# One decay-row matmul on a full 128-row stationary, and the sample-state rounds as two 32-row tiles, in a hybrid decoder step

## The edit

The decay row takes `ones_top` as its stationary, 128 rows with ones above and zeros below, and all 128 rows of `cs_rhs`. A round takes samples r and r + 4 in place of 2r and 2r + 1, each from the 32 token rows that hold its half of the samples, and writes into the two banks of `psLE` in place of the two halves of `psA`. The wait for `n_free` moves behind the matmuls that write `psA`.

```diff
+        ones_top = ss("ones_top", [P, P], F32R)
...
             if n:
                 pe.wait_ge(m_ready, n)
-            rounds = G * 4 + max(s - 2, 0)
-            if rounds:
-                pe.wait_ge(n_free, rounds)
             if G and s == 1:
                 pe.wait_ge(gt_ready, 2 * G)
             pe.matmul(psA[0:m, 384:384 + m], bg[:, at], cg[:, at], start=True, stop=True)
...
             pe.wait_ge(rb_ready, n + 1)
+            rounds = G * 4 + max(s - 2, 0)
+            if rounds:
+                pe.wait_ge(n_free, rounds)
             if c > 0:
                 if s == 2:
                     pe.wait_ge(ysb_ready, G + 1)
-                pe.matmul(per_head(psE[:, 0:GH * m]), cs_lhs[0:64, 0:P], cs_rhs[0:64, :, 0:m], start=True, stop=True)
+                pe.matmul(per_head(psE[:, 0:GH * m]), ones_top[:], cs_rhs[:, :, 0:m], start=True, stop=True)
...
-            for b in (2 * r, 2 * r + 1):
-                mm = pe.matmul(psA[:, (b % 2) * 256:(b % 2) * 256 + 256], bm[:, b, :], xds[:], start=True, stop=True)
+            for half in range(2):
+                rows = slice(half * 32, half * 32 + 32)
+                mm = pe.matmul(psLE[:, half, 0:256], bm[rows, half * 4 + r, :], xds[rows, :], start=True, stop=True)
             mm.then_inc(n_full, 1)
...
-            for b in (2 * r, 2 * r + 1):
+            for b in (r, r + 4):
                 at = (CH + b) * HEADS + G * GH
...
-            sv = st_in[:, 2 * r:2 * r + 2, :].rearrange("p b q -> p (b q)")
-            dve.tensor_tensor(sv, sv, psA[:], ALU.add).then_inc(n_free, 1)
+            sv = st_in[:].rearrange("p (f r) q -> p f r q", f=2)[:, :, r, :]
+            dve.tensor_tensor(sv, sv, psLE[:, :, 0:256], ALU.add).then_inc(n_free, 1)
...
+            dve.tensor_copy(ones_top[0:64, :], ones[0:64, :])
+            dve.tensor_scalar(ones_top[64:P, :], ones[64:P, :], 0.0, None, ALU.mult)
```

## What the kernel has to compute

```python
cs = jnp.cumsum((dt * a).reshape(b, c, chunk, h), axis=2)
seg = cs[:, :, :, None, :] - cs[:, :, None, :, :]
lmat = jnp.exp(jnp.where(causal[None, None, :, :, None], seg, -jnp.inf))
...
decay_to_end = jnp.exp(cs[:, :, -1:, :] - cs).reshape(b, c, chunk, g, r)
states = jnp.einsum("bcjgn,bcjgrp->bcgrpn", bc, decay_to_end[..., None] * xdt)
def step(s, inp):
    st, dec = inp
    return s * dec[..., None, None] + st, s
...
y_off = jnp.einsum("bcign,bcgrpn->bcigrp", cc, s_start) * jnp.exp(cs).reshape(b, c, chunk, g, r)[..., None]
```

## Baseline

| what | value |
|---|---|
| time, median of 3 runs (range) | 1978.54 us (1977.06 to 1978.57) |
| the profiled execution: its time, its span | 1980.75 us, 1979.1 us |
| busy share of the span: TensorE, VectorE, ScalarE, GpSimd | 91%, 48%, 29%, 49% |
| chain that ended last | TensorE 67%, VectorE 16% of the span |
| 300 to 400 us, in the mixer: TensorE, VectorE, ScalarE, GpSimd busy | 98.53, 68.14, 48.63, 38.20 us |
| granted TensorE clock there, share of full | 0.98 |
| L507, the rounds: 128 records for 64 matmuls | 36.1 us busy |
| L446, the decay row: 24 records of 512 columns, 8 of 256 | 11.9 and 3.1 us busy |

### Its profile

One profiled execution on the slowest core, in us unless ns is written; L12 is line 12 of the kernel. 1 busy time (PEld: TensorE's weight loads), 2 busy tenths in 40 slices (PEclk: granted clock), 3 DMA queues, 4 the chain that ended last, 5 costly groups with the idle time before them and its releaser, 6 DMA issues.

```text
span 1979.1 us, 36913 instructions
## 1 busy us (share of the span) xinstructions
PE 1793.9 (91%) x13854; PEld 1631.7 (82%) x13854; DVE 946.7 (48%) x1621; ACT 575.5 (29%) x1561; POOL 974.7 (49%) x1153
## 2 busy tenths in 40 slices
PE   3899999999999998997998778999797989999976
PEld 3888888899888997874767777779796989999975
DVE  6766567623674224663652401211226762674554
ACT  3344544423443102553441111320103220120111
POOL 3543333454433564222553594226564766777764
PEclk9999999999999999998999799999898999999988
DMA  4113221223213232113984144522321222222212
GB/s 145 57 54 99 97 91 54 88 76 110 89 54 99 97 93 78 33 33 125 313 283 186 55 128 152 210 75 85 122 69 49 74 75 85 75 76 83 85 54 97
DMA packets 52758, 198.01 MB, mean 100 GB/s; under 512 B 6305, under 2 KB 7330, under 8 KB 48802
## 3 DMA queue, kind: packets, MB, share of 16 engines
q1 hardware_dynamic: 40466, 130.57, 21.2%
q10 hardware_dynamic: 7056, 49.03, 6.5%
q0 software_dynamic: 5120, 16.78, 2.4%
HBM read 180.43 MB, written 15.92 MB: 99 GB/s over the span
## 4 chain that ended last, share of the span: by engine, by line
PE 67%; DVE 16%; DMA 5%; issue 5%; ACT 4%; POOL 2%; DVEq 1%; ACTq 0%; POOLq 0%; PEldq 0%; SPq 0%; PEld 0%
PE dps L220 49%; DVE fout L2167 4%; DMA pages<-kv_pages_dram 2%; DMA w_raw<-wstream_dram 2%; POOL w_lo L2269 1%; DVE fout L2165 1%; PE psA L507 1%; PE psLE L1539 1%; DVE fg L2173 1%; PE psY L1297 1%; PE psY L521 1%; PE psY L458 1%; PE psY L475 1%; DVE fa L2177 1%; PE psLE L448 1%
## 5 line engine op out<-in xcount | busy, mean ns | idle before, releaser
L2269 POOL TENSOR_TENSOR w_lo<-w_raw,w_hi 128x256 fp32r<-128x256 f32 x868 | 696.9, 833 | 18.1
L2265 POOL TENSOR_SCALAR w_hi<-w_raw 128x1024 fp32r<-128x1024 f32 x217 | 243.0, 1120 | 867.5 <-PE dps L220 853.4
L220 PE MATMUL dps<-xn_hi,w_hi 128*128 128x288 f32 x2320 | 519.7, 306 | 52.2 <-DVE xn_lo L309 20.0
L220 PE MATMUL dps<-xn_lo,w_hi 128*128 128x288 f32 x2320 | 504.5, 300 | 0.0
L220 PE MATMUL dps<-xn_hi,w_lo 128*128 128x288 f32 x2320 | 503.9, 299 | 0.0
L220 PEld LDWEIGHTS dps<-xn_hi,w_hi 128*128 128x128 f32 x2320 | 382.6, 193 | 88.0 <-issue 67.3
L220 PEld LDWEIGHTS dps<-xn_lo,w_hi 128*128 128x128 f32 x2320 | 382.4, 193 | 0.0
L220 PEld LDWEIGHTS dps<-xn_hi,w_lo 128*128 128x128 f32 x2320 | 381.0, 192 | 0.0
L220 PE MATMUL dps<-y_hi,w_hi 128*128 128x288 f32 (+1 forms) x992 | 227.3, 300 | 31.7 <-DVE y_lo L2181 15.0
L220 PE MATMUL dps<-y_lo,w_hi 128*128 128x288 f32 (+1 forms) x992 | 223.3, 296 | 0.0
L220 PE MATMUL dps<-y_hi,w_lo 128*128 128x288 f32 (+1 forms) x992 | 223.2, 296 | 0.0
(11 more groups left out here) (341 smaller groups left out, 2183.9 us busy)
## 6 DMA issues: line engine op xcount, KB each, us to landing
w_raw<-wstream_dram SPq DMA_DIRECT2D x217, 512.0 KB, 3.5
pages<-kv_pages_dram SPq DMA_DIRECT2D x64, 256.0 KB, 3.9
pages<-kv_pages_dram POOLq DMA_DIRECT2D x64, 256.0 KB, 3.9
st_in<-state_t_dram ACTq DMA_DIRECT2D x8, 1024.0 KB, 4.8
ssm_s_dram<-st_in ACTq DMA_DIRECT2D x8, 1024.0 KB, 5.1
kc<-mem_kt_dram ACTq DMA_DIRECT2D x4, 2048.0 KB, 8.9
vc<-mem_v_dram ACTq DMA_DIRECT2D x4, 2048.0 KB, 8.5
x_t<-x_t_dram ACTq DMA_DIRECT2D x2, 1152.0 KB, 7.7
```

The costliest lines, as they stand in the source:

```text
L220: mm = pe.matmul(dps[:, par, b, 0:cw], w, a[:, k, c0:c0 + cw], start=(k == 0 and j == 0), stop=(k == nk - 1 and j == 2))
L2265: pool.tensor_scalar(w_hi[:, par, :], w_raw[:, par, :], 1.0, 1.0, ALU.mult, ALU.mult).then_inc(w_hi_done, 1)
L2269: ins = pool.tensor_tensor(w_lo[:, par, at], w_raw[:, par, at], w_hi[:, par, at].bitcast(F32), ALU.subtract)
```

## Expected

The prediction took TensorE to set the mixer's pace. Savings from rounds, decay row and waits summed to 30 us, less 2 us for slots where VectorE or the feature chain ends last, giving 1950 us, range 1940 to 1966.

## Timing with the edit

Run time went down by 1.4%.

The changed kernel takes 1951.28 us (median of 4, 1949.28 to 1952.54) against 1978.55 us (median of 4) for the kernel before: 27.3 us less, ratio 0.9858 with a 95% interval of 0.9837 to 0.9878. In a second series beside other kernels it took 1949.58 us (median of 6) against 1977.03 us, ratio 0.9876 (0.9855 to 0.9898).

The account below looks back on a forecast made before the run.

Parts of the forecast that it names:

- TensorE sets the pace, so its savings arrive nearly in full: In the mixer TensorE is busy 98.53 of 100 us, so shortening its sequence should shorten the kernel nearly in full.
- The two row tiles overlap: In the rounds, four records of about 0.21 us become two: 0.43 us less, in 32 rounds 13.7 us.
- the forecast without any overlap: Case for the rounds: row tiles don't overlap but the rest of the change works, about 1963 us.
- The decay row pays for two changes of tiling: Around the 64-row decay matmul: one tiling throughout, with the switch ahead gone as well, saves about 12 us.
- The waits for VectorE's add would vanish: Before the psA writes TensorE waits 4.4 us in all; psA matmuls done ahead of the wait save 4 us.
- 2 us off for slots where VectorE ends last: Taken off the summed savings: 2 us for slots where VectorE or the feature chain then ends last.
- The road to slower: In 32 chunks a later add delays TensorE over 1.5 us each, 48 us against 16 saved: about 2010 us; slower 0.03.

## Afterwards

### Why the prediction was right

**The main cause.** TensorE sets the pace of the mixer and the change shortens its own sequence. By the time from one round to the next, a group of heads takes 60.03 us in place of 63.50, about 27.5 us less for the eight groups, and the kernel took 1951.28 in place of 1978.55 us. With the decay row alone changed it took 1963.17. The forecast was 1950 us within 1940 to 1966.

**TensorE sets the pace, so its savings arrive nearly in full: right.** In the last group, where VectorE has no convolution, a slot with a decay row and a round became 0.82 us shorter (10.79 to 9.97): the 0.40 of the decay row and the 0.42 of the round, each measured alone in the same slots.

**The two row tiles overlap, 0.43 us a round, 13.7 us: right.** The four records of a round held TensorE for 1.05 us before and 0.63 to 0.64 after, 13.4 us over 32 rounds. With both matmuls reading the same 32 rows, in the same two banks, it was 1.05 us again, and the kernel took 1962.00 us, where the forecast without any overlap was 1963. That is 10.7 us lost by the medians and about 8.9 by the slots, not 13.4: in the slots where TensorE waits for VectorE anyway the longer round filled part of the wait. This agrees with the Trainium skill, TensorEngine Tiling (Array Packing), Key Properties, by which different tiles can load weights and multiply in parallel. The Trainium skill says in TensorEngine Tiling (Array Packing), Gotcha 1: PSUM Pressure, that different row tiles cannot access one PSUM bank at the same time; by that, the round could no longer write two halves of psA. No run here tried it.

**The decay row pays for two changes of tiling, about 12 us: right in the sum, not in each term.** From the last psA matmul to the dense one it is 0.80 us in place of 1.20 in a chunk of 128 tokens (1.03 to 0.70 in the 64-token one). With the decay row changed alone, the slots gave 1.54 us a group, 12.3 us. The matmul has twice the rows and isn't slower for it; from its start to the next matmul's it fell from 0.43 to 0.31 us, where the forecast had 0.23. The step ahead of it made up for that: it fell by 0.17 us (0.20 to 0.03), forecast at 0.1. The step behind fell by 0.11 as forecast. The Trainium skill, TensorEngine Tiling (Array Packing), Key Properties, says that a change of tiling mode drains the engine. The trace agrees in that each border costs time, these 0.1 to 0.2 us; a drain itself isn't seen in it.

**The waits for VectorE's add would vanish, 4 us: wrong as a step.** The recorded wait fell only from 4.4 to 3.6 us. The step set the 0.7 us of psA matmuls against a recorded wait of 0.6, as if the add stood still against TensorE's work and the record were the whole delay. But the change also takes 0.8 us out of TensorE's slot, and TensorE reaches the wait sooner; VectorE's order of work, with its convolution and activation ahead of the add, is the same. The slot between the first two rounds of a group is 10.71 us against 9.97 in the last group: 0.74 us are still VectorE's, before 0.87. In the next slot it is 0.20 against 0.34. Over seven groups that is 6.6 us of delay left of 8.5, some 2 us gained.

With the rounds and the wait changed and the decay row left as it was, each of the two slots fell by 0.75 us, 0.33 more than a round saves: 4.6 us in seven groups on top of the rounds' own saving. With the decay row changed as well, 0.21 us a slot, 2.9 us in all, is lost again. So the size of 4 us was near, and the way there was not: the delay shrank and didn't vanish.

The same step was too small the other way: it missed what the moved wait prevents. With the wait put back ahead of the psA matmuls and all else changed, TensorE waited 11.1 us in 14 places, and the two slots grew from 10.71 and 10.18 to 11.25 and 10.73, nearly what they are with the decay row changed alone (11.25 and 10.72). With the old wait the faster rounds are worth nothing in these two slots. The move gained little against the kernel before and kept about 7.5 us of the other two gains from being lost in the mixer. In the totals of 10 executions each this showed as 2.3 us with a standard error near 1.8, which decides neither for it nor for nothing.

**2 us off for slots where VectorE ends last: about right.** It is the 2.9 us just named. The terms for TensorE come to 13.4 and 12.3 us and the slots to about 27.5, so waits and discount together are about 1.8 us; forecast were 4 less 2. That the net came out so close is in part luck, since the recorded wait was expected to go and mostly stayed.

**The road to slower, late adds that hold the decay matmuls by 1.5 us each: not taken.** The longest such wait was 0.5 us.

### What to carry to other kernels

A small matmul with 64 rows between full ones can cost more in changes of tiling than in columns: read the starts of its neighbours, and if spare rows can be multiplied by zeros, do it in the tiling around it. Small contractions that must be tiled anyway should be issued in pairs on different row tiles and banks. When one engine's slot is shortened, look at what the other must finish in it, and place each wait right before the first instruction that needs it; that can decide whether the gain is kept.

### What the runs showed of the hardware

**Stretches at the lower clock make most of the noise in the mixer.** Five windows of 2 us in the changed kernel with the wait for the add put back ahead of the psA matmuls (the early wait); the granted clock is the third column from the right, the first busy time is TensorE's:

```profile
214.00:216.00 2.00, 2.00 (x20) 1.75 (x16) 0.69 (x1) 1.66 (x2) 1.88 (x3) 1.00 0.00 0
216.00:218.00 2.00, 2.00 (x11) 2.00 (x11) 0.84 (x3) 0.21 (x1) 1.96 (x3) 0.51 0.00 0
218.00:220.00 2.00, 2.00 (x9) 1.81 (x8) 0.94 (x3) 1.57 (x3) 0.00 (x0) 0.50 0.19 66
220.00:222.00 2.00, 2.00 (x10) 2.00 (x10) 0.69 (x1) 1.54 (x5) 0.00 (x0) 0.50 1.04 401
222.00:224.00 2.00, 2.00 (x14) 2.00 (x13) 0.00 (x0) 0.00 (x0) 0.00 (x0) 0.79 0.92 376
```

TensorE was busy all through, ahead of the fall and behind it, and ran at the lower of its two levels, 1.2 GHz, while the clock was low. Between the mixer's first round and its last, such stretches lie between a group's last round and the next group's first, behind the group's ten narrow sums (20 records of one column), and the time there takes steps of 1.5 us: 30.42, 31.95 and 33.49 us with the early wait, 30.85, 32.36 and 33.96 with only the decay row changed. How many a trace has differs from one execution to the next. The trace of the kernel after has 2 such steps more than the one before, which turns the 27.5 us that the mixer saves into the 24.5 measured between its marks. No run here settles what brings them on.

**A 32-row tile by itself saves no time.** Four records of 256 columns took 1.05 us to the next line's start with 64 rows, 1.05 with 32 rows in one row tile, and 0.63 when two row tiles shared the time.
